# A gated DeltaNet scan on TensorE: chunks of 128 tokens cut to chunks of 64, two at a time

**Trace summary.** How to read it: one execution, slowest core, us unless ns; L and a number is a source line. 1 busy time by engine, 2 the same in 40 slices (tenths; PEclk the granted TensorE clock), 3 DMA queues, 4 the chain that set the end, 5 groups by cost and what they waited for, 6 DMA issues and landing times.

```text
span 2629.6 us, 28014 instructions
## 1 busy us (share of the span) xinstructions
PE 2225.3 (85%) x10908; PEld 1331.6 (51%) x10908; DVE 757.6 (29%) x1510; ACT 537.2 (20%) x1176; POOL 257.9 (10%) x281
## 2 busy tenths in 40 slices
PE   6999899998878998999991898999887788878883
PEld 3455688996433443444440466799873333333332
DVE  2031565442271111111115244645242011111114
ACT  2011563332101111111110214433210011111111
POOL 0000002210001111111110000112001111111100
PEclk8999999998898999999995999899788898898996
DMA  9566100000147999999968001000028999898982
GB/s 359 203 217 228 67 1 1 1 1 5 48 187 309 401 402 376 388 388 390 373 269 338 24 9 65 1 1 1 5 92 325 369 366 366 365 367 362 366 342 116
DMA packets 139168, 558.30 MB, mean 212 GB/s; under 512 B 30254, under 2 KB 64154, under 8 KB 88986
## 3 DMA queue, kind: packets, MB, share of 16 engines
q1 hardware_dynamic: 113978, 495.58, 47.5%
q0 software_dynamic: 23040, 37.80, 3.8%
q10 hardware_dynamic: 2016, 23.07, 2.1%
HBM read 556.36 MB, written 46.14 MB: 229 GB/s over the span
## 4 chain that ended last, share of the span: by engine, by line
PE 61%; DMA 25%; DVE 6%; SPq 4%; ACT 2%; issue 2%; POOL 0%; POOLq 0%; ACTq 0%; DVEq 0%
PE bank L758 55%; DMA ring<-in_moe_w_up 19%; PE bank L761 6%; DMA arena<-in_moe_w_up 2%; DVE arena L1259 2%; DMA ring<-in_w_ada 1%; SPq L541 1%; DMA arena<-y_rows 1%; SPq L472 1%; SPq L575 1%; DMA arena<-h_rows,arena 1%; ACT arena L1893 1%; SPq L531 1%; DVE arena L1282 1%; DVE ring L1256 0%
## 5 line engine op out<-in xcount | busy, mean ns | idle before, releaser
L758 PE MATMUL bank<-ring,arena 128*64 128x512 f32 (+3 forms) x2480 | 863.4, 617 | 105.8 <-DMA ring<-in_moe_w_up 84.9
L758 PE MATMUL bank<-arena 128*128 128x128 f32 (+9 forms) x3740 | 769.0, 367 | 45.6 <-DMA ring<-in_moe_w_up 38.9
L758 PEld LDWEIGHTS bank<-arena 128*128 128x128 f32 (+3 forms) x3740 | 464.9, 184 | 218.9 <-issue 199.9
L758 PEld LDWEIGHTS bank<-ring,arena 128*64 128x64 f32 (+2 forms) x2480 | 306.3, 162 | 441.4 <-issue 429.3
L1890 ACT ACTIVATE arena<-bank 128x256 f32<-128x256 f32 (+7 forms) x470 | 238.3, 520 | 719.4 <-PE bank L758 468.0
L761 PE MATMUL bank<-cst,arena 128*128 128x128 f32 (+2 forms) x1502 | 236.9, 298 | 134.6 <-DVE arena L1259 99.2
L761 PEld LDWEIGHTS bank<-cst,arena 128*128 128x128 f32 (+2 forms) x1502 | 196.6, 174 | 280.8 <-issue 138.2
L1256 DVE TENSOR_TENSOR arena<-arena,bank 128x256 f32<-128x256 f32 (+1 forms) x96 | 40.9, 426 | 780.8 <-ACT arena L1893 770.5
L758 PE MATMUL bank<-ring,h_t 128*128 128x384 f32 (+5 forms) x800 | 211.9, 427 | 17.4 <-ACT h_t L1893 17.4
L1893 ACT ACTIVATE arena<-bank 128x256 f32<-128x256 f32 (+1 forms) x86 | 33.4, 388 | 773.0 <-PE bank L758 773.0
L758 PEld LDWEIGHTS bank<-ring,h_t 128*128 128x128 f32 x800 | 137.7, 208 | 78.9 <-ACT h_t L1893 18.6
(11 more groups left out here) (155 smaller groups left out, 1306.5 us busy)
## 6 DMA issues: line engine op xcount, KB each, us to landing
ring<-in_moe_w_gate SPq DMA_DIRECT2D x96, 1024.0 KB, 11.9
ring<-in_moe_w_up SPq DMA_DIRECT2D x96, 1024.0 KB, 16.1
ring<-in_moe_w_down SPq DMA_DIRECT2D x96, 1024.0 KB, 12.5
arena<-in_moe_w_gate SPq DMA_DIRECT2D x32, 1024.0 KB, 10.0
arena<-in_moe_w_up SPq DMA_DIRECT2D x32, 1024.0 KB, 14.0
arena<-in_moe_w_down SPq DMA_DIRECT2D x32, 1024.0 KB, 11.2
ring<-in_w_ada SPq DMA_DIRECT2D x52, 576.0 KB, 5.1
arena<-y_rows ACTq DMA_DIRECT2D x6, 3072.0 KB, 12.5
```

Source lines behind the costliest of these rows:

```text
L758: return pe.matmul(o, a, b, start=first, stop=last)
```

**Old kernel.**

- median of 3 runs: 2631.39 us
- the profiled execution: 2631.37 us, span 2629.6 us
- granted TensorE clock, mean over the span: 0.912 of 2.4 GHz
- TensorE busy: 2225.3 us (85%)
- DVE, ACT, POOL busy: 757.6, 537.2, 257.9 us
- scan of layer 0, from its first `rb` to the last read of `o`: 405.58 to 619.28 us: 213.70 us
- scan of layer 1, the same: 1694.40 to 1890.11 us: 195.71 us

**Reference program.**

```python
gc = jnp.cumsum(to_chunks(g), axis=-1)                      # sums of gates inside a chunk of 64
decay = jnp.where(tri_incl, jnp.exp(jnp.where(tri_incl, diff, 0.0)), 0.0)   # diff = gc_i - gc_j
a_mat = jnp.where(tri_strict, jnp.einsum('bhnid,bhnjd->bhnij', kb, kf) * decay, 0.0)
tmat = lax.linalg.triangular_solve(a_mat + eye, ...)        # inverse of a unit triangular matrix
u = tmat @ vb;  w = tmat @ (kb * eg)                        # eg = exp(gc)
attn = jnp.einsum('bhnid,bhnjd->bhnij', qf, kf) * decay
def step(S, xs):                                            # over the chunks, in order
    v_new = u_i - w_i @ S
    o = qg_i @ S + at_i @ v_new
    S = S * jnp.exp(gl_i) + kd_i.T @ v_new                  # gl: last sum of the chunk
```

**Modification.** The tables and programs of all engines are rewritten for chunks of 64 tokens. A tile of 128 tokens holds two chunks: tokens 0 to 63 on partitions 0 to 63, tokens 64 to 127 on partitions 64 to 127. A matrix of one chunk and head is 64 by 64; both chunks of a tile together are 128 partitions by 4 heads times 64 elements, half of what a tile took. Each matmul becomes two, one per chunk, on opposite quarters of the array: rows and columns 0 to 63, and rows and columns 64 to 127 (`a`). Their outputs lie in one PSUM bank on different partitions. In `kk` and `qk` both read partitions 0 to 63, where the turned keys and queries lie; in `sn0` and `sn1` both read the rows of one chunk and write its update of the state to both halves, so that the state stands on both. With 4 blocks of 16 in a chunk in place of 8, `m2`, `m4t` and `x1` go. The state passes through two chunks in a step: `ws`, `vnew`, `sdec` and `sn` are now each done twice, in the order `ws0`, `v0`, `sn0`, `s0`, `ws1`, `v1`, `sn1`, `s1`. `ws0` and `ws1` use one quarter only. `bt`, `attt` and `qgt` are matmuls with a stacked identity (`own`) in place of transposes.

The exponentials of the sums of gates, until now three small ACT instructions and one of POOL per step and direction, are made once per layer ahead of the scan, from sums within chunks; this adds 2 matmuls, 2 DVE, 4 ACT and 1 POOL instruction of 8 to 32 elements and a wait of ACT for `gc.left`.

```diff
+    put('own', r == q)
+    put('le_c', r <= q)
+    put('ge_c', r >= q)
+    put('big_f', np.where(r >= q, 0, 1e30))
+    put('big_b', np.where(r <= q, 0, 1e30))
...
-        for n in ('cum', 'att', 'dec', 'kd', 'b', 'bt', 'z', 'n', 'b2', 'b2t', 'b4', 'b4t', 'attt', 'r', 'qgt'):
+        for n in ('r', 'x0', 'x2'):
             for w in W:
                 w[n] = blocks.pop()
-        for d, w in enumerate(W):
-            for n in (('qg', 'kdec'), ('vnew', 'u'), ('s', 'stmp')):
+        for n in (('cum', 'att'), ('dec', 'kd'), ('b', 'bt'), ('z', 'n'), ('b2', 'b2t'), ('b4', 'b4t'), ('b8', 'm'), ('mt', 'm2t'),
+                  ('imt', 'attt'), ('qg', 'qgt'), ('kdec', 'wt'), ('vnew', 'u'), ('s0', 's1'), ('s2', 'stmp')):
+            for w in W:
                 v = blocks.pop()
                 w[n[0]], w[n[1]] = v[:, 0:256], v[:, 256:512]
...
+            'm2t': [('ACT', 'scan.m'), ('ACT', 'scan.mt')],
+            'x2': [('ACT', 'scan.x0'), ('DVE', 'scan.m2t')],
...
+            'ws0': [('ACT', 'scan.wt')], 'sn0': [('DVE', 'scan.v0'), ('Pool', 'scan.kdec')],
+            'ws1': [('ACT', 'scan.wt'), ('DVE', 'scan.s0')], 'sn1': [('DVE', 'scan.v1')],
+            'o': [('DVE', 'scan.v1'), ('ACT', 'scan.attt'), ('ACT', 'scan.qgt')]}
...
+        def half_of(k, d):
+
+            return k if d == 0 else 1 - k
+
+        def state(w, n):
+
+            return w[f's{n % 3}']
...
-        PE_SCAN = in_turn(('rb', 'kk', 'qk', 'bt', 'b2', 'b2t', 'attt'),
-                          ('z1', 'b4', 'b4t', 'z2', 'b8', 'z3', 'm', 'mt', 'rb+', 'x0', 'm2', 'm2t', 'kk+', 'm4t', 'qk+', 'x1', 'x2',
-                           'u', 'wt', 'bt+', 'qgt', 'ws', 'b2+', 'b2t+', 'o', 'sn', 'attt+'), list(SCAN))
+        PE_SCAN = in_turn(('rb', 'kk', 'qk', 'bt', 'b2', 'b2t', 'z1', 'b4', 'b4t', 'attt'),
+                          ('z2', 'b8', 'rb+', 'z3', 'kk+', 'm', 'mt', 'qk+', 'x0', 'm2t', 'bt+', 'x2', 'b2+', 'u', 'wt', 'b2t+', 'qgt',
+                           'ws0', 'z1+', 'sn0', 'b4+', 'ws1', 'b4t+', 'sn1', 'o', 'attt+'), list(SCAN))
...
+        DVE_SCAN = in_turn(('dd', 'big', 'kk', 'kb', 'b', 'z', 'att', 'b2', 'z1'),
+                           ('z2', 'dd+', 'big+', 'z3', 'kk+', 'kb+', 'b+', 'imt', 'att+', 'm2t', 'z+', 'x2', 'b2+', 'u', 'v0', 'sdec0', 'z1+',
+                            's0', 'v1', 'sdec1', 's1', 'o'),
+                           ('dd', 'big', 'kk', 'kb', 'b', 'z', 'att', 'b2', 'z1', 'z2', 'z3', 'imt', 'm2t', 'x2', 'u', 'v0', 'sdec0', 's0',
+                            'v1', 'sdec1', 's1', 'o'))
+        ACT_SCAN = in_turn(('dec', 'bt', 'b2t', 'b4', 'b4t', 'attt'),
+                           ('b8', 'dec+', 'm', 'mt', 'x0', 'bt+', 'wt', 'b2t+', 'qgt', 'b4+', 'b4t+', 'o', 'attt+'),
+                           ('dec', 'bt', 'b2t', 'b4', 'b4t', 'attt', 'b8', 'm', 'mt', 'x0', 'wt', 'qgt', 'o'))
+        POOL_SCAN = in_turn(('cum', 'rv', 'rk', 'n', 'qg', 'kdec'),
+                            ('cum+', 'n+', 'rv+', 'rk+', 'qg+', 'kdec+'), ('cum', 'rv', 'rk', 'n', 'qg', 'kdec'))
...
+                for d in range(2):
+                    mm(bank[0][:, 0:32].rearrange("p (i n) -> p i n", n=8)[:, :, 4 * d:4 * d + 4], C('le' if d == 0 else 'ge'),
+                       GG[:, :, 4 * d:4 * d + 4])
+                for c in range(2):
+                    a = slice(64 * c, 64 * c + 64)
+                    last = mm(bank[4 * c][:, 32:64].rearrange("p (i n) -> p i n", n=8), ones[a, :], GG[a, :, :])
...
+                        if name == 'ws0':
+                            wait('DVE', 'scan.s1', l, s - 1, d)
...
+                            for c in range(2):
+                                a, b = slice(64 * c, 64 * c + 64), slice(64 * h, 64 * h + 64)
+                                tok = slice(P * h + 64 * c, P * h + 64 * c + 64)
+                                q, k = GQ[:, i, tok], GK[:, i, tok]
+                                if name == 'rb':
+                                    if h == 0:
+                                        last = mm(o[a, 0:256], ones[a, 0:64], w['cum'][a])
+                                elif name in ('bt', 'attt', 'qgt'):
+                                    last = mm(o[a, b], w[{'bt': 'b', 'attt': 'att', 'qgt': 'qg'}[name]][a, b], C('own')[a])
+                                elif name == 'u':
+                                    last = mm(o[a, b], w['imt'][a, b], w['x2'][a, P * h:P * h + 64])
+                                elif name == 'wt':
+                                    last = mm(o[a, b], w['x2'][a, P * h + 64:P * h + P], w['imt'][a, b])
+                                elif name in ('ws0', 'ws1'):
+                                    n = int(name[-1])
+                                    if c == half_of(n, d):
+                                        last = mm(o[a, b], w['wt'][a, b], state(w, 2 * s + n)[a, b])
+                                elif name == 'o':
+                                    n = half_of(c, d)
+                                    if s > 0 or n > 0:
+                                        mm(o[a, b], w['qgt'][a, b], state(w, 2 * s + n)[a, b], True, False)
+                                    last = mm(o[a, b], w['attt'][a, b], w['vnew'][a, b], s == 0 and n == 0, True)
+                                elif name in ('sn0', 'sn1'):
+                                    n = half_of(int(name[-1]), d)
+                                    t = slice(64 * n, 64 * n + 64)
+                                    last = mm(o[a, b], w['kdec'][t, b], w['vnew'][t, b])
+                                elif name in ('x0', 'x2'):
+                                    x, y = {'x0': ('z', 'r'), 'x2': ('m2t', 'x0')}[name]
+                                    last = mm(o[a, P * h:P * h + P], w[x][a, b], w[y][a, P * h:P * h + P])
+                                else:
+                                    x, y = {'kk': (k, k), 'qk': (q, k), 'b2': ('bt', 'b'), 'b2t': ('b', 'bt'),
+                                            'z1': ('b2', 'z'), 'b4': ('b2t', 'b2'), 'b4t': ('b2', 'b2t'), 'z2': ('b4', 'z'),
+                                            'b8': ('b4t', 'b4'), 'z3': ('b8', 'z'), 'm': ('z', 'n'), 'mt': ('n', 'z'),
+                                            'm2t': ('m', 'mt')}[name]
+                                    x, y = (v if not isinstance(v, str) else w[v][a, b] for v in (x, y))
+                                    last = mm(o[a, b], x, y)
...
+                for c in range(2):
+                    a = slice(64 * c, 64 * c + 64)
+                    last = tt(GD[a], bank[4 * c][a, 32:64].rearrange("p (i n) -> p i n", n=8), GC[a], ALU.subtract)
+                last.then_inc(*done('DVE', 'gc.left', l))
...
+                        over = (P, 4, 64)
...
+                        elif name in ('s0', 's1'):
+                            n = int(name[-1])
+                            wait('PE', 'scan.sn' + name[-1], l, s, d)
+                            if (s, n) == (0, 0):
+                                last = dve.tensor_copy(state(w, 1), o('sn0')[:, 0:256])
+                            else:
+                                wait('DVE', 'scan.sdec' + name[-1], l, s, d)
+                                last = tt(state(w, 2 * s + n + 1), o('sn' + name[-1])[:, 0:256], w['stmp'], ALU.add)
...
+                wait('DVE', 'gc.left', l)
+                func(EG, GC, ACT.Exp).then_inc(*done('ACT', 'gc.eg', l))
+                func(EKD, GD, ACT.Exp).then_inc(*done('ACT', 'gc.ekd', l))
+                for c in range(2):
+                    last = func(EGL[c], bank[4 * c][:, 32:64].rearrange("p (i n) -> p i n", n=8), ACT.Exp)
+                last.then_inc(*done('ACT', 'gc.egl', l))
...
-                            last = copy_out(w[name], o(name)[:])
+                            last = copy_out(w[name], o(name)[:, 0:w[name].shape[-1]])
```

More of the change, by code:

```diff
@@ L621, in build @@
-            'o': [('DVE', 'scan.vnew'), ('ACT', 'scan.attt')],
-            'sn': [('DVE', 'scan.vnew'), ('Pool', 'scan.kdec')]}
-        TAKEN = {n: [('DVE', 'scan.' + n)] for n in ('b2', 'z1', 'z2', 'z3', 'm2t', 'x1', 'x2', 'u', 'sn')}
-        TAKEN |= {n: [('ACT', 'scan.' + n)] for n in ('attt', 'b2t', 'b4', 'b4t', 'b8', 'm', 'x0', 'm2', 'm4t', 'wt', 'qgt')}
-        TAKEN |= {'rb': [('DVE', 'scan.dd'), ('ACT', 'scan.egl')], 'kk': [('DVE', 'scan.kk')], 'qk': [('DVE', 'scan.att')],
+            'qgt': [('Pool', 'scan.qg')],
@@ new lines, in build @@
+            'ws0': [('ACT', 'scan.wt')], 'sn0': [('DVE', 'scan.v0'), ('Pool', 'scan.kdec')],
+            'ws1': [('ACT', 'scan.wt'), ('DVE', 'scan.s0')], 'sn1': [('DVE', 'scan.v1')],
+            'o': [('DVE', 'scan.v1'), ('ACT', 'scan.attt'), ('ACT', 'scan.qgt')]}
+        TAKEN = {n: [('DVE', 'scan.' + n)] for n in ('b2', 'z1', 'z2', 'z3', 'm2t', 'x2', 'u')}
+        TAKEN |= {n: [('ACT', 'scan.' + n)] for n in ('attt', 'b2t', 'b4', 'b4t', 'b8', 'm', 'x0', 'wt', 'qgt')}
+        TAKEN |= {'rb': [('DVE', 'scan.dd')], 'kk': [('DVE', 'scan.kk')], 'qk': [('DVE', 'scan.att')],
@@ L627, in build @@
```

(15 more changed lines are left out.)

197 lines of the change are left out of this document (64 added, 133 removed), and 3 rows, old and new, of the table last.

**Forecast.** The scans were taken as bound by the number of TensorE's records times their length. 207 + 24 + 3 + 3 = 237 us against 409.4, 172 less than 2631.4, gave 2459 us; range 2440 to 2600.

**Outcome.** New time over old: 0.9275, so faster.

The changed kernel takes 2440.71 us, median of 4 runs (2435.25 to 2444.12); the kernel before, in the same rounds, 2631.39 (2627.59 to 2633.20). The ratio is 0.9275, 95% interval 0.9255 to 0.9295: 190.7 us less, where 172 were forecast. The profiled execution took 2435.25 us, its span is 2433.5.

What follows compares the result with a forecast made beforehand.

Steps and rivals of the forecast that it cites:

- Opposite quarters run at once: Scan matmuls on TensorE: both chunks' products overlap, so a name with 8 matmuls per direction before is 8 turns.
- the serial case: Rival for the scans: one quarter after the other, clock held; scans 381 us, 28 less, 2603 us; chance 0.10.
- Turns: TensorE in both scans: 2624 turns at 60 ns, 157.4 us; with `x0`, `x2`, `rb` and `ws`, 207 us.
- Uncovered time and clock: Both scans: 12 us of uncovered waits per layer, 24 in all, plus 3 for small stalls and a fallen clock.
- the norm and the table loads: DVE's norm passes before `z` and ACT's table loads before `dec` exceed the slack: 5 us of the 12 per layer.
- the term for clock and small stalls: Both scans: small stalls inside steps and a fallen clock at head and tail, 3 us.
- The rival: Scans: quarters run at once, but at 1.2 GHz for a third of the work, costing 59 us: 2518 us; chance 0.08.
- Exponentials: Ahead of each scan: sums and exponentials put DVE and ACT instructions before the query and key copies, 1.5 us per layer, 3.
- the case in which DVE sets the pace: Rival for the scan steps: DVE's 44 instructions wait, about 33 us per step in place of 27.6: 2503 us; chance 0.07.

Runs made afterwards that it cites:

- the two runs with doubled names: Changed kernel with `b8`, `m`, `mt`, `m2t` issued twice: 2460.79 us; with their chunk 0 products issued three times and chunk 1 once: 2486.87 us.
- the later rounds: Five common rounds of the unedited changed kernel, earlier state decays on DVE, alternately issued `ws` products, and both edits; the unedited one took 2429.88 us, ratio 0.9247.

**Why the prediction was right, point by point.**

**Opposite quarters run at once.** This carried the forecast and held. 32 records in 0.93 us is shown in the timeline; the serial case would be 32 records of 58 ns, 1.86 us. The rule of the Trainium skill that spoke against it (TensorEngine Tiling, "Gotcha 1: PSUM Pressure") does not hold for these tiles: the 16 records of one direction write one bank, in its upper and lower 64 partitions, and take 8 turns. By the rule the scans would be near 381 us; they are 221. The trace is in line with the Trainium skill, PSUM — Partial Sum Buffer, "PSUM bank collisions raise a hardware error", where each bank in each partition is a memory of its own. I had set that section against the rule without saying that it repeats the rule for row tiles, and reports an error where two of them write the same bank and the same group of 32 partitions. Here they write different partitions of the bank; no run here tries the same ones.

**Turns.** I took 60 ns; they are 58, the low end of my bounds. 2624 turns are 152.2 us, where the sum had 157.4. `x0` and `x2` took 109 ns a turn (28.0 us for 29.2), `rb` 0.90 us for both directions (7.2 for 7.5), `ws` I leave at 13.0. (Where it stands alone, as in the last step below, its 16 records take 0.98 us, less than the 1.09 of sixteen one behind the other, so that term is if anything too large.) That is 200.4 for 207. That turns are what counts, and that they are counted on the busier quarter, the two runs with doubled names show: 52 and 56 ns for each added turn.

**Uncovered time and clock.** The sum had 24 us and 3. The scans are 20.6 us over 200.4: 12.7 of idle TensorE (116.78 less 110.12, and 104.23 less 98.21) and 7.9 in which it counts as busy beyond its turns, with a lower clock and breaks in the stream. The places were as named: the head (403.96 to 408.76 in the chain, DVE and ACT alone), the state's passage, the table loads, the norm, the last step. At the head TensorE is idle for 2.0 us in layer 0, where I had 3. But at the norm and the table loads, where I had 5 us, the chain passes through DVE and ACT while TensorE still has other names to read; it stood idle for 1.2 us there. Waits for DVE's ring tiles, the ones at `z` and `dec` among them, are only 3.5 us in a whole scan:
```profile
PE bank L769 <- DVE ring L1274: 3.5, 4, 1.9
PE bank L769 <- DVE arena L1274: 1.5, 4, 0.6
PE bank L769 <- issue: 1.1, 3, 0.5
```
(waits of TensorE in the scan of layer 0 of the changed kernel: total us, times, longest us.) So idle time was set at nearly twice what came, and the term for clock and small stalls too low: I had 3 us, and 7.9 came. Of these the clock is at most 6: it was at half for 12.2 us of the scans. The sum of both terms was 27 for 20.6; that it came out near is in part two errors in opposite directions.

**The clock.** The rival had it low for a third of the work. Windows of the changed kernel, columns as above:
```profile
479.00:514.50 35.50, 32.37 (x946) 31.13 (x943) 20.69 (x49) 11.78 (x29) 4.35 (x8) 1.00 0.01 4
514.50:535.00 20.50, 10.77 (x106) 10.42 (x107) 8.50 (x13) 6.78 (x8) 0.00 (x0) 0.50 0.06 14
```
The granted clock is 1.00 (2.4 GHz) through the dense steps. It is 0.50 (1.2 GHz) for 3.4 us at each head, whose window shows 0.89 in layer 0, and for the last 5.3 us of the scan of layer 0. Ahead of that end TensorE had stood idle for 0.34 us (before 512.73) and 0.61 us (before 514.48) until the state was there. But these waits do not explain the fall. The first row below is that end; the next two are the end of layer 1 in the same trace, the last two the end of layer 0 in another execution of the same kernel.
```profile
514.48 5.33 PE L769 MATMUL bank<-arena 64*64 64x64 f32 x80 [0.61 <-DVE arena L1274]
...
1692.04 0.98 PE L769 MATMUL bank<-arena 64*64 64x64 f32 x16 [0.61 <-DVE arena L1274]
1693.25 2.10 PE L769 MATMUL bank<-arena 64*64 64x64 f32 x64 [0.23 <-issue]
...
511.28 0.98 PE L769 MATMUL bank<-arena 64*64 64x64 f32 x16 [0.61 <-DVE arena L1274]
512.49 2.10 PE L769 MATMUL bank<-arena 64*64 64x64 f32 x64 [0.23 <-issue]
```
In both of the others the same waits of 0.34 and 0.61 us stand before, and the 80 records take 3.31 us, with the clock at 1.00. So the fall cost 2.0 us in this execution. It did not come in the other, whose scans still are 220.9 us, and what brings it on is open. My argument that the new stream keeps its clock since it does not alternate was right for the steps; the end and the heads are not covered by it. One reading in it was wrong: `sn` did not bring the clock back after 1.74 us. In the trace of the kernel before it stays at 0.50 until 523.16 us, 6.8 us in all. In both scans together it was low for 46.5 us before and for 12.2 us after.

**Exponentials.** The sum had 3 us for making them ahead. From the start of the products that sum the gates to the first `rb` it is 6.17 us in the changed kernel (396.89 to 403.06) and 6.97 in the kernel before (398.61 to 405.58): no longer, but 0.8 us shorter. And put back into the scan they cost nothing either: ACT is busy for 11 of 26 us.

**DVE.** I counted 18.6 us of it per step; it was busy for 15.4 to 18.0. With 22.8 us more in both scans these grew by 7.9, so the case in which DVE sets the pace (2503 us) was far off, but its margin is not free: a third of what is added shows.

**The whole.** 237 us were forecast, 234 for the scans and 3 for the exponentials ahead of them; 221.0 and nothing came: 6.6 less in turns, 6.4 in what is uncovered, 3 in the exponentials, 16.0 together. The profiled execution took 2435.25 us, 23.7 under the forecast of 2459; the other 7.7 are those outside the scans. The median is 5.5 us above that execution, which leaves 2.3. No step of the mechanism failed. But nearly all terms were set too high, which put the time at the very end of the range: 2440.71 us is 0.7 above its lower bound of 2440, and the later rounds had the same kernel at 2429.88. That it fell inside the range and not just below is luck. Had the turn been taken at the 58 ns of the only settled stream in the profile, 5 of the 18 us would not have been missed.

What part of the gain is the shorter stream and what part the end of the alternation is shown only in halves. The scans lose 32.6 us when the alternation and its products are taken from the kernel before. The rest, some 156, is left for the quarters, the smaller products and the three names that went, and no run divides it. An estimate: with no two products paired, 2176 of the turns and the wide names would count twice, and the scans would be near 381 us, so some 160 of the 188 us hang on the pairing. A kernel that puts the alternation back into the changed one was not tried.

**What to carry to other kernels.**

When matmuls are small in rows and columns, count turns of the busiest quarter of the array, not records: two products of 64 by 64 on opposite quarters cost one, if their records alternate in the program. Order decides it: eight of one quarter and then eight of the other gave back 39 of the 188 us. Before explaining a fallen clock by the wait ahead of it, look at the same place in a second trace: here the same two waits stood before a clock of 0.50 once and of 1.00 twice. And where each term of a sum leans to the safe side, the sum lands at the end of the range.

**What the runs showed of the hardware.**

- Records on opposite quarters run at once even when both write one bank: 16 turns of 64 columns in 0.93 us, 58 ns each, with two records to a turn.
- TensorE starts records of the other quarter ahead of those that stand before them in the program, but only about three: sets of eight records per quarter took 10 turns where alternating ones took 8 (36 against 29 ns a record).
- Added work on one quarter cost 56 ns a turn, though the other quarter stood idle beside it; the same number of records on both cost 26.5 us in place of 57.3.
- With products of 64 and of 128 rows of weights in turn, 48 records of `o` and `sn` took 9.0 us, and the clock fell to 0.50 among them; without the 16 of 64 rows, worth 1.9 us by themselves, the 32 that were left took 2.90 us at a clock of 1.00.
- The same 80 records after the same waits took 5.33 us at a clock of 0.50 and 3.31 us at 1.00.
- Small extra instructions on ACT and POOL (24 exponentials and 8 products a scan) did not show in the time.
